# Gates right after the selection, constants asked for at another unit, and v's residual in halves

### Which function is being tuned?

```python
def peer_ffn(x, w_q, subkeys, u, v):
    ...
    def block(xc):                                   # 128 tokens
        q = (xc @ w_q).reshape(PEER_CHUNK, PEER_HEADS, 2, half)
        sc = jnp.einsum('thpd,hpnd->thpn', q, subkeys).astype(jnp.float32)
        s1, i1 = lax.top_k(sc[:, :, 0], PEER_TOPK)   # 16 of 128 keys, twice
        s2, i2 = lax.top_k(sc[:, :, 1], PEER_TOPK)
        ...
        top, pos = lax.top_k(cand, PEER_TOPK)        # 16 of their 256 sums
        idx = jnp.take_along_axis(cidx, pos, axis=-1).reshape(PEER_CHUNK, PEER_HEADS * PEER_TOPK)
        gate = jax.nn.softmax(top, axis=-1).reshape(PEER_CHUNK, PEER_HEADS * PEER_TOPK)
        u_e = jnp.take(u, idx, axis=0)               # u, v: 16384 x 1024
        v_e = jnp.take(v, idx, axis=0)
        act = jax.nn.gelu(jnp.einsum('ted,td->te', u_e, xc).astype(jnp.float32))
        return jnp.einsum('te,ted->td', (gate * act).astype(v_e.dtype), v_e)
...
x = layer_norm(DN_ALPHA * x + peer_ffn(...), ln_g[l, 1], ln_b[l, 1])
```

### Which lines change?

The gates are computed at c = 14 in VectorE's program instead of c = 20, right behind the selection. ScalarE takes their exponential at c = 21 (before 19), TensorE transposes indices and gates at c = 23 (before 20), and VectorE unpacks them at c = 22 (before 21). One-hot groups start at c = 26 instead of 22, five in nine half steps instead of one in two. Between c = 12 and 25 VectorE has one list per c instead of four in five half steps, so some lists move behind; GpSimd issues the lists that belong before c = 14 (before 20) ahead of the gates. GpSimd loads the next stage's constants at the list `LATER` (taken from k = 58) instead of list 96 + 30. For the norm behind each expert layer, the first half of each tile's residual and statistics stands between the two halves of `turned_back` on VectorE instead of behind both.

```diff
@@ -29,7 +29,7 @@
 DENSE = S - LOOKED
 GROUPS = DENSE // 4
 N_PLAIN, N_ROWS, LATE = 6, 6, 6
-YIELDS, LISTED, SPREAD, LOOKS = 15, 20, 22, 8
+YIELDS, GATED, TURNED, LISTED, SPREAD, LOOKS = 15, 14, 22, 23, 26, 8
 PAIRS, FOURTHS = 64, 32
 LISTS = PAIRS + FOURTHS
 TWO_PI = 2.0 * math.pi
@@ -221,11 +221,11 @@
     steps, looks, tokens, gathers, at, q = {}, {}, [], [], 0, 0
     for c in range(64):
         for j in range(2):
-            n = 1 if c >= SPREAD and (2 * (c - SPREAD) + j) % 2 == 0 else 0
+            n = 1 if c >= SPREAD and (2 * (c - SPREAD) + j) % 9 % 2 == 0 else 0
             steps[c, j] = list(range(at, min(at + n, GROUPS + 2)))
             at = min(at + n, GROUPS + 2)
             gathers += [q + N_ROWS] * len(steps[c, j])
-            n = 1 if c >= LOOKS and (2 * (c - LOOKS) + j) % 5 < 4 and q < LISTS else 0
+            n = 1 if c >= LOOKS and q < LISTS and ((2 * (c - LOOKS) + j) % 5 < 4 if c < GATED - 2 or c >= SPREAD else j == 0) else 0
             looks[c, j] = list(range(q, q + n))
             q += n
         tokens.append(4 * max(0, at - 2))
@@ -238,10 +238,11 @@
         looks[k] = list(range(q, q + n))
         q += n
     assert q == 2 * LISTS and last is not None
-    return steps, looks, tokens, gathers, last
-
-
-STEPS_AT, LOOKS_AT, TOKENS, GATHERS, ALL_LOOKED = peer_schedule()
+    later = min(q for k in range(58, 128) for q in looks[k]) + N_ROWS
+    return steps, looks, tokens, gathers, last, later
+
+
+STEPS_AT, LOOKS_AT, TOKENS, GATHERS, ALL_LOOKED, LATER = peer_schedule()
 
 
 
@@ -1690,7 +1691,7 @@
                                 build(i)
                             if i >= 2:
                                 place(i - 2, 2 * c)
-                    if c == LISTED - 1:
+                    if c == LISTED - 2:
                         for t in range(2):
                             e.wait_ge(s_sel, 2 * l + t + 1)
                             e.activation(Peer.sel[t][2], Peer.sel[t][2], ACT.Exp).then_inc(s_gexp, 1)
@@ -2175,18 +2176,27 @@
                     if front <= k and k + lead < nk:
                         left(k + lead)
 
+            def residual(stage, t, h):
+
+                u, xp = use[stage, 2 * t + h], x[:, t, h * 512:(h + 1) * 512]
+                e.wait_ge(*u.filled)
+                e.scalar_tensor_tensor(out=xp, in0=xp, scalar=ALPHA, in1=u.view, op0=ALU.mult,
+                                       op1=ALU.add).then_inc(u.freed[0], 1)
+
+            def stats(stage, t, h):
+
+                e.wait_ge(*use[stage, 2 * t + h].freed)
+                me.did(e.bn_stats(st[:, (2 * t + h) * 6:(2 * t + h + 1) * 6], x[:, t, h * 512:(h + 1) * 512]))
+
             def norm_steps(i, stage, tiles=(0, 1)):
+                halves_left = (1,) if stage in ("peer_v0", "peer_v1") else (0, 1)
                 for t in tiles:
                     xt = x[:, t, :]
-                    for h in range(2):
-                        u, xp = use[stage, 2 * t + h], x[:, t, h * 512:(h + 1) * 512]
-                        e.wait_ge(*u.filled)
-                        e.scalar_tensor_tensor(out=xp, in0=xp, scalar=ALPHA, in1=u.view, op0=ALU.mult,
-                                               op1=ALU.add).then_inc(u.freed[0], 1)
+                    for h in halves_left:
+                        residual(stage, t, h)
                     yield
-                    for h in range(2):
-                        e.wait_ge(*use[stage, 2 * t + h].freed)
-                        me.did(e.bn_stats(st[:, (2 * t + h) * 6:(2 * t + h + 1) * 6], x[:, t, h * 512:(h + 1) * 512]))
+                    for h in halves_left:
+                        stats(stage, t, h)
                     me.wait()
                     me.did(e.bn_aggr(mv[:, t, :], st[:, t * 12:(t + 1) * 12]))
                     r = rstd[:, t:t + 1]
@@ -2505,11 +2515,11 @@
                     for j in range(2):
                         if c and j:
                             gated(c - 1)
-                        if (c, j) == (LISTED, 0):
+                        if (c, j) == (GATED, 0):
                             gates()
-                        if (c, j) == (LISTED + 1, 0):
+                        if (c, j) == (TURNED, 0):
                             turned_gates()
-                        if c < LISTED - 1 and (c, j) != (0, 0):
+                        if c < GATED and (c, j) != (0, 0):
                             for _ in range(YIELDS):
                                 next(steps, None)
                         for i in STEPS_AT[c, j]:
@@ -2519,7 +2529,7 @@
                                 place(i - 2, c)
                         for q in LOOKS_AT[c, j]:
                             look(q)
-                    if c == LISTED - 2:
+                    if c == GATED - 1:
                         for _ in steps:
                             pass
                 gated(63)
@@ -2532,8 +2542,12 @@
                         look(q)
                     if after:
                         after(k)
-                for i in (0, 2):
-                    turned_back(l, i)
+                turned_back(l, 0)
+                for t in range(2):
+                    residual(f"peer_v{l}", t, 0)
+                for t in range(2):
+                    stats(f"peer_v{l}", t, 0)
+                turned_back(l, 2)
 
             def turned_back(l, i):
 
@@ -3217,7 +3231,7 @@
                 e.wait_ge(s_idx, l + 1)
                 pairs_out(Peer.idx, Peer.listed, s_list)
                 e.wait_ge(s_list, 96 * l + 32)
-                early = N_ROWS + sum(len(LOOKS_AT[c, j]) for c in range(LISTED) for j in range(2))
+                early = N_ROWS + sum(len(LOOKS_AT[c, j]) for c in range(GATED) for j in range(2))
                 for q in range(early):
                     look_up(l, q)
                 fourths_out(Peer.idx, Peer.listed, s_list)
@@ -3239,7 +3253,7 @@
                         e.wait_ge(*use["u", l, 63].freed)
                         ln_load(l, 1)
                         fold_load(l)
-                    if q == LISTS + 30:
+                    if q == LATER:
                         later()
 
             def keys_load(l):
```

### What does the profiler show before the change?

One profiled execution on the slowest core, in us unless ns is written; L12 is line 12 of the kernel. 1 busy time (PEld: TensorE's weight loads), 2 busy tenths in 40 slices (PEclk: granted clock), 3 DMA queues, 4 the chain that ended last, 5 costly groups with the idle time before them and its releaser, 6 DMA issues.

```text
span 2160.6 us, 32850 instructions
## 1 busy us (share of the span) xinstructions
PE 2011.0 (93%) x13084; PEld 1842.1 (85%) x13084; DVE 1384.3 (64%) x2732; ACT 599.7 (28%) x1179; POOL 659.0 (31%) x631
## 2 busy tenths in 40 slices
PE   9999995899999998989999499999999499999999
PEld 9877995899998987867799499999998488777887
DVE  7567499677744344358759957774314725877885
ACT  3455411232200000026530023320000203665554
POOL 1000013888842333000101478884133510000000
PEclk9999998999999999989999799999999799999999
DMA  7546588999999999824558899999999993343665
GB/s 262 176 149 204 183 255 328 351 393 395 386 409 389 356 409 409 312 80 136 165 196 289 304 351 394 390 389 408 370 343 409 362 349 119 108 147 113 189 193 167
DMA packets 168952, 612.42 MB, mean 283 GB/s; under 512 B 19600, under 2 KB 19776, under 8 KB 168544
## 3 DMA queue, kind: packets, MB, share of 16 engines
q1 hardware_dynamic: 107712, 391.63, 50.4%
q0 software_dynamic: 60368, 217.38, 26.5%
q10 hardware_dynamic: 720, 1.31, 0.2%
HBM read 606.89 MB, written 1.05 MB: 281 GB/s over the span
## 4 chain that ended last, share of the span: by engine, by line
PE 64%; DMA 18%; DVE 14%; ACT 1%; issue 1%; POOL 1%; ACTq 0%; DVEq 0%; POOLq 0%
PE ps L981 18%; PE ps L1012 12%; DMA plain<-in_peer_v 12%; PE ps L684 5%; DMA big<-in_peer_v,big 4%; PE ps L720 4%; PE ps L723 4%; PE ps L727 3%; PE ps L767 3%; PE ps L687 3%; DVE big L2328 2%; PE ps L967 2%; DVE big L2096 2%; DVE big L2324 2%; PE ps L819 1%; PE ps L756 1%
## 5 line engine op out<-in xcount | busy, mean ns | idle before, releaser
L1012 PE MATMUL ps<-big,plain 128*128 128x160 f32 x4096 | 600.0, 305 | 29.5 <-DMA plain<-in_peer_v 20.3
L1012 PEld LDWEIGHTS ps<-big,plain 128*128 128x128 f32 x4096 | 568.1, 192 | 61.7 <-DMA plain<-in_peer_v 33.0
L981 PE MATMUL ps<-big,plain 128*128 128x160 f32 x4096 | 580.5, 302 | 1.0 <-DMA plain<-in_peer_u 0.8
L981 PEld LDWEIGHTS ps<-big,plain 128*128 128x128 f32 x4096 | 563.9, 191 | 1.9 <-issue 1.0
L2501 DVE SCALAR_TENSOR_TENSOR big<-big 128x1024 f32<-128x1024 f32 x188 | 241.5, 1284 | 311.6 <-DMA big<-in_peer_v,big 309.1
L2090 DVE TENSOR_TENSOR lo<-raw,hi 128x1024 fp32r<-128x1024 f32 (+1 forms) x195 | 236.2, 1219 | 102.8 <-ACT hi L1491 102.3
L3179 POOL DMA_INDIRECT big<-in_peer_v,big x192 | 192.1, 1001 | 278.4 <-DVE big L2501 255.1
L3179 POOL DMA_INDIRECT big<-in_peer_ur,big x192 | 221.2, 1152 | 145.6 <-DVE big L2495 91.6
L2495 DVE CUSTOM_DVE_ANT_0 big<-big 128x1024 f32<-128x1024 f32 x192 | 241.7, 1269 | 10.4 <-DMA big<-in_peer_ur,big 10.2
L1491 ACT ACTIVATE hi<-raw 128x1024 fp32r<-128x1024 f32 (+1 forms) x195 | 204.7, 1055 | 148.5 <-PE ps L727 53.0
L3168 POOL TENSOR_SCALAR lnp<-iota,selT 128x128 f32<-128x128 f32 x160 | 193.2, 1213 | 3.2
(11 more groups left out here) (402 smaller groups left out, 2301.1 us busy)
## 6 DMA issues: line engine op xcount, KB each, us to landing
plain<-in_peer_u SPq DMA_DIRECT2D x256, 512.0 KB
plain<-in_peer_v SPq DMA_DIRECT2D x256, 512.0 KB
raw<-in_ret_vg SPq DMA_DIRECT2D x32, 512.0 KB
raw<-in_peer_q SPq DMA_DIRECT2D x24, 512.0 KB
raw<-in_ffn_up SPq DMA_DIRECT2D x22, 512.0 KB
raw<-in_ffn_down SPq DMA_DIRECT2D x22, 512.0 KB
raw<-in_ffn_gate SPq DMA_DIRECT2D x18, 512.0 KB
raw<-in_ret_qk SPq DMA_DIRECT2D x16, 512.0 KB
```

The lines of the kernel that those rows point to most:

```text
L981: ins = e.matmul(u.view[:, j * DENSE:(j + 1) * DENSE], w[:, k, :], Peer.xT[:, k, :], start=k == 0, stop=k == 7)
L1012: ins = e.matmul(us[b // 2].view[:, b % 2 * DENSE:(b % 2 + 1) * DENSE], w[:, b * 128:(b + 1) * 128], experts[:, k, :], start=k == 0 and b ...
```

### How fast was the old version?

| | before |
|---|---|
| time, median of 3 runs (range) | 2161.8 us (2160.9 to 2163.95) |
| profiled execution: time, span | 2162.51 us, 2160.6 us |
| TensorE matmul busy | 2011.0 us (93%) |
| VectorE busy | 1384.3 us (64%) |
| ScalarE busy | 599.7 us (28%) |
| GpSimd busy | 659.0 us (31%) |
| DMA, mean over the span | 283 GB/s |

### What did the forecast say?

In the expert layers TensorE was taken to set the pace, except at two points where it stands still for VectorE. Gains of 42 + 25 - 4 = 63 us gave 2098 us, range 2080 to 2124.

### Did it help?

Faster: a run takes 0.96% less time than it did.

The changed kernel takes 2141.83 us (median of 4 runs, 2139.76 to 2144.55) against 2162.88 us for the kernel before (now four runs): ratio 0.9904, 95% interval 0.9886 to 0.9921. It is faster by about 21 us, a third of the 63 us forecast.

The account below looks back on a forecast made before the run.

Parts of the forecast that it names:

- 42 us from the gates: First stage, both layers: TensorE's wait of about 27 us for the gates vanishes; counted as 21 us per layer.
- 25 us from the constants: Layer 1: asking later removes GpSimd's 47.10 us pause; 25 of TensorE's 29 us wait for the memory's normalisation gained.
- 4 us given back: Second-weights stages: eight more gathers per layer, and layer 1 loses its gather-free pause; together some 4 us lost.
- a few us in the spread steps: First stage, one-hot groups: TensorE still waits a few us there, allowed for in the 21 us per layer.
- GpSimd not keeping up with the denser groups: First stage: TensorE waits for GpSimd throughout, moved lookups hold the second stage's end; near 2175 us, slower given 0.04.
- The residual in halves: End of layer 0: the halved residual is worth under 1 us.

### Why was the prediction right in its direction and wrong in its size?

The forecast was 2098 us (2080 to 2124); the kernel takes 2141.8 us. It is faster, and by the two things that were named, but the sum of 42 us from the gates, 25 us from the constants and 4 us given back fails in its first term above all: the two first stages (the u units) shortened by 2.8 and 6.1 us, 8.9 us where 42 were counted. The two second stages (the v units) gave 9.4 us together, where the other terms make 21.

- **Main cause: the wait for the gates was not removed, it moved to the first one-hot group.** The prediction let TensorE's wait of 27 us vanish in each layer, 21 us net. The gates did come at 365.1 instead of 381.7, and TensorE turned them at 367.25 without waiting. But TensorE then waited 19.5 us (19.0 us in layer 1) for the first group at line 968. Before, GpSimd gathered 26 lists ahead of the gates, 14 of them while TensorE stood still, and the first group asked for 29; after, it gathers 15 ahead and the first group asks for 27. Twelve lists instead of three now stand between the gates and the first group. With one of GpSimd's two rows per group on VectorE the wait was still 19.5 and 17.7 us; when, beyond that, no lists stood between gates and groups (with four fewer lists in the first stage), it was zero in both layers, the first stages fell from 324.7 and 322.7 us to 303.1 and 303.7, and the kernel from 2128.1 to 2091.9 us. The prediction counted how early GpSimd could start and not what its program, and VectorE's, still held in front of the first group: it wrote of "a few us in the spread steps".

- **Inside that wait.** In the changed kernel GpSimd sat 8.56 us until the copies of indices and gates had landed. Letting it gather on without them moved its restart from 379.3 to 371.7, yet the wait only fell to 17.3 and 15.5 us and the time to 2134.1 us, since each further list then waited for VectorE to free a buffer, and VectorE for the list's landing. With no lists in front of the group GpSimd still sat 7.92 us for the copies, and TensorE did not wait. So the wait belongs to the row of lists, and the copies only add to it.

- **GpSimd's throughput was a real term, and it was seen.** The prediction named GpSimd not keeping up with the denser groups as the way to end slower. It cost TensorE 7.1 and 6.9 us in small waits at later groups. With one of GpSimd's two one-hot rows per group built by VectorE these waits vanished, and the kernel took 2128.1 us instead of 2141.8.

- **The constants: right mechanism, size too large.** In layer 1 GpSimd's pause of 47.1 us at the constants' load and TensorE's wait of 29.25 us for the memory's normalisation are gone. The prediction counted 25 us. The later request alone, on the kernel before, gives 17.6 us in layer 1 and takes 3.5 us in layer 0. Undone in the changed kernel it costs 7.6 us in layer 1 and gives 3.2 us back in layer 0: there the moved lists had already cut the pause from 47.1 to 30.4 us and the wait to 17.5 us. The gains of the two parts overlap: the later request alone gives 14 us by stages, the rest of the change without it about 14 us (ratio 0.9934), and both 21 us.

- **What was given back was mis-sized.** The prediction put 4 us, from 3.1 us lost in 73 us beside gathers, which it read from TensorE's busy time, 69.92 of 73 us. But the loss hardly shows there: from start to start a v unit takes 2.56 us beside gathers and 2.19 us in the pause of layer 0, 17 units in 37.23 us, where weight loads fill 36.86 of 37 us. In the stretch that was read, weight loads filled only 63.44 of 73 us, which would have told it. The Trainium skill, "Perfetto Trace Analysis", section "Identifying the Most-Contended Engine", says that the share of matmul busy time is not a good measure of how close TensorE is to its roofline, and names MFU (the arithmetic done, as a share of the peak) and the weight loads' busy share instead; this trace agrees, with matmuls at 96% and weight loads at 87% in that stretch. A unit and a list are 1 MB, which in 2.56 us is 409 GB/s, the rate at which the DMA stays while lists are gathered: it sets the pace there, and a pause without gathers is a gift to TensorE. With the later request alone, which ends the pause and moves no list, layer 0's second stage grew from 334.0 to 337.5 us; in the changed kernel, with eight more lists, it was 339.2 us, and layer 1's 331.0 us instead of 328.2. That is 0.2 and 0.35 us for each of the eight lists, where the units give 0.37, but stages left alone differ by up to 2.5 us between runs. But in the kernel with no lists between gates and groups, which puts four further lists there, the second stages were 6.9 and 5.8 us longer (338.4 to 345.3, 330.7 to 336.5), so a fixed price per list is not shown.

- **The residual in halves: as predicted, under 1 us.** Between the layers the change gives 0.5 us (183.8 to 183.4 us; 182.2 to 183.1 us in the five other kernels with it, 183.8 us with the constants' request alone moved): behind the last transposes one statistics operation of 0.70 us stands where two took 1.21 us.

What stays open: that lists in front of the group are the cause was shown by taking all of them away at once; which of VectorE's (15 to 20) and GpSimd's (15 to 26) would alone be enough to hold the group was not run. What a list moved into the second stage costs is open too: two comparisons give about 0.2 to 0.4 us, one gives 1.5 to 1.7 us.

### What carries over to other kernels?

When a wait is removed, walk the programs of all engines from the freed point to the next place where the waiting engine needs them, and count what stands in between: work that used to be done during the wait now has to fit somewhere, and here it was twelve gathers in front of the first one-hot group. Price a stream beside another by the start-to-start time of its units or by weight loads, not by how busy TensorE looks. A pause that starves one engine may be feeding another; the gain of closing it is what is left after the stream it yielded to slows down.

### What did the runs show of the hardware that was not expected?

Ten small copies from SBUF to SBUF (4 and 16 KB), issued from 365.67 on beside the u stream and the gathers in flight, took long to land, 6.6 to 9.4 us. The slowest stands in the chain of the changed kernel (start, length, what):

```profile
367.21 9.40 DMA big<-big
376.62 2.68 issue
380.59 7.42 DMA big<-in_peer_ur,big
```

GpSimd's pair of one-hot rows took 1.59 us when VectorE was idle and 3.42 us beside VectorE's reduction of lists (lines of the timeline after):

```profile
405.60 1.59 POOL L3182 TENSOR_SCALAR lnp<-iota,selT 128x128 f32<-128x128 f32 x2
...
414.12 3.42 POOL L3182 TENSOR_SCALAR lnp<-iota,selT 128x128 f32<-128x128 f32 x2
414.21 0.40 DVE L2451 SCALAR_TENSOR_TENSOR big<-ps,big 128x232 f32<-128x232 f32 x1 [1.38 <-ACT big L1667]
...
414.53 1.28 DVE L2505 CUSTOM_DVE_ANT_0 big<-big 128x1024 f32<-128x1024 f32 x1
```

The Trainium skill, "SBUF — State Buffer", section "SBUF: two separate sides", says that a GpSimd operation that reads SBUF and a VectorE operation with two SBUF inputs take turns at a shared pair of ports, each for a whole instruction; these lines agree, since the reduction (1.28 us) reads rows and copies from SBUF and the pair grows by 1.8 us.
